# The adaLN condition product of the first block: all of it on TensorE, in four 32-column tiles of one chunk at once

## The chip, the cores and the metric

One core of a Trainium2 chip runs the whole program. The metric is the device time of one launch in microseconds, the median over runs of the same program.

## The reference

The program computes two transformer blocks of two layers each, in float32, for one sequence of 256 tokens of width 1024. The change touches the first block only, and in it one line, the product that gives six vectors of 1024 numbers (shift, scale and gate for the mixer and for the mixture of experts) from one condition vector:

```python
cond = jax.nn.silu(c)                       # c: 1 x 1024
for l in range(2):
    mod = cond @ w_ada[l] + b_ada[l]        # w_ada[l]: 1024 x 6144, 25 MB
    shift1, scale1, gate1, shift2, scale2, gate2 = split(mod)
    h = x * (1 + scale1) + shift1
    y = token_mixer(h, ...)                 # w_in 1024 x 3840; attention of 8 heads; spatial gating; w_out
    x = layer_norm(ALPHA * x + gate1 * y)
    h = x * (1 + scale2) + shift2
    y = moe_ffn(h, ...)                     # 64 experts, top 8
    x = layer_norm(ALPHA * x + gate2 * y)
```

## The kernel before, in words

Each engine has its own program, written out by hand in the functions `sync`, `gpsimd`, `tensor`, `scalar` and `vector` of `first_block`; the order of the code is the order of the work, and semaphores join them. PSUM is handed out by `Banks`: `take` plans the users of each bank, `claim` makes TensorE wait until the bank's last user has freed it, `fill` and `read` signal and wait for a full bank, `evacuated` waits until it has been emptied.

`w_ada` of a layer is read in 12 chunks of 512 columns (`("ada", c)`, 2 MB each) and `w_in` in 8 chunks (`("in", c)`). After the first four ada chunks the list `stream` sets in which order they come through the four slots of `ringA`; `last_use` and `slot_free` say what SyncE waits for before it loads a slot again.

The twelve ada chunks are worked on in three ways.

- Chunks 0 to 3 (shift1, scale1) are needed first. TensorE multiplies them in `early_ada`: a weight of 32 equal columns of `cond`, one 512-column moving tile for each of the 8 row groups k, and chunk c goes to the PSUM partitions 32c to 32c+31. In layer 0 chunk after chunk, as they land; for layer 1 row group after row group, at the end of layer 0. ScalarE copies the bank to `ada_rows`, TensorE turns it into columns (L744), VectorE adds the bias in `take_early` (L1305, L1309).
- Chunks 4 to 7 are summed by VectorE in `sum_chunk` (L1294, L1297: 8 instructions of 128x512 for a chunk), in between its work on gating and softmax.
- Chunks 8 to 11 are summed by GpSimd (L650, L653, L654: 15 instructions for a chunk), and only after them does GpSimd issue the loads of the first layer norm's parameters (L660, `f_lnp`).
- For each of the chunks 4 to 11 TensorE makes columns of the sums with four one-column products in `ada_columns` (L864). They stand between `gate_columns` and the scores of the attention heads, at the places that `beside` names.

The mixer in TensorE's order: products with `w_in` for q, kv, u, v (L893), four `gate_columns` (L772), small transposes (L907, L917), the spatial product (L926), then nine rounds over the heads: scores (L943), the transposes of the probabilities (L952), and in every second round the product with v (L962); rounds 1 to 4 carry a `gate_columns` ahead of the scores. In between VectorE and ScalarE do the softmax (L1417 to L1427). Then come the transposes of the gated branch (L754) and the two branch products (L981).

Of the kernel before, what the change touches and what calls it, by code (L numbers as in the profile page):

```python
# [20 lines left out]
P = 128  # L21
D = 1024
S = 256
DT = D // P
MT = S // P
DEPTH = 2
# [153 lines left out]
def first_block(nc, a, x_tok, consts):  # L180

    with ExitStack() as ctx:
# [42 lines left out]
        def part(n):  # L225
# [43 lines left out]
        ada_rows = hid_high[:, 0, :]  # L269
# [7 lines left out]
        sums = hid_high  # L277

        late_sums, late_part = [lnp[:, h, :].rearrange("p (b c) -> p b c", b=2) for h in range(2)]
# [6 lines left out]
                 "b_slot3", "early_summed", "late_summed", "early_used", "late_used", "pool_steps", "ada_used", "mod_ready",  # L286
# [14 lines left out]
        early_summed, late_summed = each["early_summed"], each["late_summed"]  # L301
        early_used, late_used = each["early_used"], each["late_used"]
# [25 lines left out]
        def plan(l):  # L328
# [10 lines left out]
            banks.take("rest ada", 1)  # L339
            for g in range(4):  # L340
                banks.take(("gates", g), (0, 2, 3, 0)[g])
            for g in range(2):
                banks.take(("wsT", g), 4 + g)
# [4 lines left out]
            for h in range(QH + 1):  # L348
                if 1 <= h <= 4:
                    banks.take(("gates", 3 + h), 0)  # L350
                if h < QH:
                    banks.take(("score", h), 4 + h % 2)
                if h:
                    banks.take(("probT", h - 1), 6 + (h - 1) % 2)
                    if h % 2:
                        banks.take(("oT", h // 2), 2 + (h // 2) % 2)
            for g in range(2):
# [56 lines left out]
        def columns(b):  # L414
# [8 lines left out]
        stream += [("in", 0), ("ada", 8), ("in", 1), ("in", 2), ("in", 3), ("ada", 9), ("in", 4), ("ada", 4),  # L423
                   ("in", 5), ("ada", 5), ("ada", 10), ("in", 6), ("ada", 6), ("in", 7), ("ada", 7), ("ada", 11)]
# [8 lines left out]
        last_use |= {a_in[4 + c]: ("gates", 2 * c + 1) for c in range(4)}  # L433
        last_use |= {a_wa: ("branch", DT - 1), a_wb: ("branch", DT - 1), a_out: ("out", 0, 1),
# [10 lines left out]

        def sums_free(eng, c):

            if c >= 2 * third + 2:
                eng.wait_ge(late_used, c - 2 - 2 * third + 1)
            elif third + 2 <= c < 2 * third:  # L450
                eng.wait_ge(early_used, c - third - 1)
# [26 lines left out]
        def sync(sp):  # L478
            for l in range(DEPTH):
                banks = layer_banks[l]  # L480
                def slot_free(n):
# [3 lines left out]
                    elif old >= third:  # L485
                        c = stream[old][1]
                        sp.wait_ge(late_summed if c >= 2 * third else early_summed, c % third + 1)
# [140 lines left out]
        def gpsimd(pool):  # L628
            for l in range(DEPTH):
# [13 lines left out]
                pool.wait_ge(cond_ready, 1)  # L643
                for c in range(2 * third, n_ada):
                    n = a_ada[c]
                    a_filled(pool, n, l)
                    sums_free(pool, c)

                    w, out, engine = rows8(slotA(n)), late_sums[:, c % 2, :], nc.gpsimd
                    step(engine.tensor_scalar(out, w[:, 0, :], cond[:, 0:1], None, ALU.mult))  # L650
                    for k in range(1, DT):
                        part_ = late_part[:, k % 2, :]
                        step(engine.tensor_scalar(part_, w[:, k, :], cond[:, k:k + 1], None, ALU.mult))  # L653
                        last = engine.tensor_tensor(out, out, part_, ALU.add)  # L654
                        if k < DT - 1:
                            step(last)
                    last.then_inc(late_summed, 1)
                banks.read(pool, "rest ada")
# [58 lines left out]
        def tensor(pe):  # L717
# [6 lines left out]
            def early_ada(l):  # L724

                ps = banks.claim(pe, ("ada rows", l))
                if l:
                    for c in range(third):
                        pe.wait_ge(ada_landed[c], 32 * l + 32)
                steps = [(c, k) for k in range(DT) for c in range(third)] if l else \  # L730
                    [(c, k) for c in range(third) for k in range(DT)]
                for c, k in steps:
                    if l == k == 0:
                        pe.wait_ge(ada_landed[c], 32)
                    last = mm(ps[32 * c:32 * c + 32, :], cond[:, k:k + 1].broadcast_to([P, 32]), ada_place(l, c)[:, k, :],
                              start=(k == 0), stop=(k == DT - 1))
                    if c < third - 1 and k == DT - 1:
# [4 lines left out]
                ps = banks.claim(pe, ("ada cols", l))  # L742
                for t in range(4):
                    last = turn(ps[:, t * P:(t + 1) * P], ada_rows[:, t * P:(t + 1) * P], ident[:, :])  # L744
                banks.fill(last, ("ada cols", l))
# [100 lines left out]
            for l in range(DEPTH):  # L846
# [8 lines left out]
                def ada_columns(c):  # L855

                    if c == 2 * third:
                        banks.claim(pe, "rest ada")
                    ps = banks.t[banks.uses["rest ada"][0]]
                    late = c >= 2 * third  # L860
                    pe.wait_ge(late_summed if late else early_summed, c % third + 1)
                    for t in range(4):
                        col = 4 * (c - third) + t
# [2252 lines left out]
```

## Time and profile before

| | before |
|---|---|
| time, median of 3 runs | 3819.32 us (3819.1 to 3820.02) |
| the profiled execution's own time | 3822.81 us |
| its span | 3820.9 us |
| mean granted TensorE clock | 0.924 |
| busy: PE, DVE, ACT, POOL | 3397.0, 1660.0, 829.7, 602.2 us |
| mean DMA rate | 209 GB/s |

The first block's layer 0 lasts from the start to about 959 us, and its mixer to about 290 us; layer 1's mixer lies between 959 and 1206 us. PE is TensorE's matmul stream, PEld its weight loads, DVE VectorE, ACT ScalarE, POOL GpSimd, SP SyncE. A float32 matmul instruction is two records in the trace, so `x64` of L735 is 32 matmul instructions.

### The profile page before, as it was taken

What the parts mean: (1) busy time and instruction counts of PE and PEld (TensorE: products, weight loads), DVE (VectorE), ACT (ScalarE), POOL (GpSimd) and SP (SyncE); (2) the same over time, 40 slices, a digit from 0 to 9 for tenths busy, and PEclk for the clock granted to TensorE, in tenths of its full rate; (3) what the DMA queues carried; (4) which work ended last, traced back from release to release, by engine and by line L of the source; (5) the groups of instructions that cost most, each with busy time, mean ns of one, the idle gap of its engine ahead of it and who ended that gap; (6) DMA issues with size and microseconds to landing.
All of it is one profiled execution on the core that took longest, in us unless ns stands there. A gap on an engine that the chain in (4) does not pass through costs nothing.

```text
span 3820.9 us, 45626 instructions
## 1 busy us (share of the span) xinstructions
PE 3397.0 (89%) x18903; PEld 2369.8 (62%) x18903; DVE 1660.0 (43%) x2757; ACT 829.7 (22%) x1162; POOL 602.2 (16%) x556
## 2 busy tenths in 40 slices
PE   7988999996978899999498878878989986988799
PEld 3755343332656343333398768776989885878498
DVE  1424333334434333332645564543545456554454
ACT  1211111110130111111233421212333343211132
POOL 4501333331630233333100000000000000000000
PEclk9988999998978999999699979988999997899899
DMA  8546999998744999999653300013555430010452
GB/s 283 202 170 272 394 385 389 385 383 337 265 168 175 376 388 381 381 385 384 245 195 112 127 23 18 27 67 109 196 175 181 150 127 23 1 45 23 143 183 94
DMA packets 305399, 799.21 MB, mean 209 GB/s; under 512 B 57030, under 2 KB 155868, under 8 KB 251308
## 3 DMA queue, kind: packets, MB, share of 16 engines
q1 hardware_dynamic: 245804, 727.16, 50.5%
q0 software_dynamic: 58848, 67.05, 5.3%
q8 instruction: 152, 2.49, 0.3%
q10 hardware_dynamic: 544, 2.10, 0.1%
q14 instruction: 51, 0.42, 0.0%
HBM read 989.01 MB, written 53.48 MB: 273 GB/s over the span
## 4 chain that ended last, share of the span: by engine, by line
PE 83%; DVE 10%; DMA 2%; ACT 2%; issue 2%; SPq 0%; POOL 0%; DVEq 0%; POOLq 0%; ACTq 0%
PE f_bank L811 17%; PE s_bank L2091 14%; PE f_bank L832 8%; PE s_bank L2128 6%; PE f_bank L772 4%; PE f_bank L893 3%; PE s_bank L2287 2%; PE s_bank L2171 2%; PE f_bank L792 2%; PE s_bank L2078 2%; PE s_bank L2302 2%; PE s_bank L2159 2%; PE s_bank L2398 2%; PE s_bank L2297 2%; PE f_bank L981 2%
## 5 line engine op out<-in xcount | busy, mean ns | idle before, releaser
L811 PE MATMUL f_bank<-f_ringA,f_arena 128*64 128x512 f32 x3072 | 685.5, 599 | 15.0 <-DMA f_ringA<-in_w_up,f_chosen 14.9
L811 PEld LDWEIGHTS f_bank<-f_ringA,f_arena 128*64 128x64 f32 x3072 | 216.1, 138 | 404.1 <-issue 402.8
L2091 PE MATMUL s_bank<-s_hT_high_parts,s_highA_parts 128*128 128x256 f32 x1408 | 403.2, 286 | 25.6 <-DVE s_hT_parts L2647 25.6
L2091 PE MATMUL s_bank<-s_hT_parts,s_highA_parts 128*128 128x256 f32 x1408 | 402.6, 286 | 0.0
L2091 PE MATMUL s_bank<-s_hT_high_parts,s_ringA_parts 128*128 128x256 f32 x1408 | 402.4, 286 | 0.0
L832 PE MATMUL f_bank<-f_ringB,f_arena 128*64 128x512 f32 x1536 | 346.1, 592 | 2.1 <-DVE f_arena L1598 2.1
L1583 DVE TENSOR_TENSOR f_arena<-f_arena,f_bank 128x256 f32<-128x256 f32 x96 | 58.8, 613 | 589.6 <-ACT f_arena L1193 589.6
L2091 PEld LDWEIGHTS s_bank<-s_hT_high_parts,s_highA_parts 128*128 128x128 f32 x1408 | 274.7, 195 | 28.3 <-issue 26.9
L1114 ACT ACTIVATE f_arena<-f_bank 128x512 f32<-128x512 f32 (+1 forms) x266 | 144.8, 583 | 608.8 <-PE f_bank L792 277.2
L2091 PEld LDWEIGHTS s_bank<-s_hT_parts,s_highA_parts 128*128 128x128 f32 x1408 | 274.8, 195 | 1.4
L2091 PEld LDWEIGHTS s_bank<-s_hT_high_parts,s_ringA_parts 128*128 128x128 f32 x1408 | 274.5, 195 | 0.0
L832 PEld LDWEIGHTS f_bank<-f_ringB,f_arena 128*64 128x64 f32 x1536 | 111.5, 137 | 219.4 <-issue 216.8
L2426 ACT ACTIVATE s_arena<-s_bank 128x512 f32<-128x512 f32 (+1 forms) x232 | 125.8, 553 | 469.5 <-PE s_bank L2287 271.9
L2656 DVE TENSOR_TENSOR s_ringA_parts<-s_ringA,s_highA_parts 128x4096 fp32r<-128x4096 f32 x44 | 194.7, 4425 | 46.8 <-ACT s_highA_parts L2438 46.8
L1592 DVE TENSOR_TENSOR f_arena<-f_bank,f_gate_b 128x512 f32<-128x512 f32 x192 | 132.9, 692 | 173.8 <-PE f_bank L832 158.1
L2668 DVE TENSOR_TENSOR s_ringB_parts<-s_arena,s_highB_parts 128x2048 fp32r<-128x2048 f32 x44 | 100.8, 2292 | 193.2 <-ACT s_highB_parts L2448 193.1
L1193 ACT ACTIVATE f_arena<-f_bank 128x256 f32<-128x256 f32 x96 | 36.9, 385 | 655.3 <-PE f_bank L811 655.3
L2448 ACT ACTIVATE s_highB_parts<-s_arena 128x2048 fp32r<-128x2048 f32 x44 | 84.3, 1915 | 385.5 <-PE s_bank L2128 382.8
L2438 ACT ACTIVATE s_highA_parts<-s_ringA 128x4096 fp32r<-128x4096 f32 x44 | 159.0, 3615 | 13.7 <-PE s_bank L2091 13.7
L772 PE MATMUL f_bank<-f_hT,f_ringA 128*128 128x256 f32 x640 | 155.9, 407 | 2.7 <-ACT f_arena L1114 2.7
L2026 POOL DMA_DIRECT2D s_w<-in_decay_w x2 | 1.6, 794 | 964.8 <-SPq L2014 964.8
L772 PEld LDWEIGHTS f_bank<-f_hT,f_ringA 128*128 128x128 f32 x640 | 130.4, 206 | 27.0 <-ACT f_arena L1114 4.2
(420 smaller groups left out, 5807.7 us busy)
## 6 DMA issues: line engine op xcount, KB each, us to landing
f_ringA<-in_w_gate SPq DMA_DIRECT2D x128, 1024.0 KB
f_ringA<-in_w_up SPq DMA_DIRECT2D x128, 1024.0 KB
f_ringB<-in_w_down SPq DMA_DIRECT2D x128, 1024.0 KB
s_ringA<-in_ffn_in SPq DMA_DIRECT2D x88, 1024.0 KB, 7.7
f_ringA<-in_w_ada SPq DMA_DIRECT2D x46, 1024.0 KB, 13.2
s_arena<-in_ffn_out SPq DMA_DIRECT2D x44, 1024.0 KB, 6.5
s_ringA<-in_w_in SPq DMA_DIRECT2D x40, 1024.0 KB, 6.2
f_ringA<-in_w_in SPq DMA_DIRECT2D x28, 1024.0 KB, 13.1
```

The source lines that it names most:

```text
L772: last = mm(ps[:, t * S:(t + 1) * S], w[:, k, t * P:(t + 1) * P], hT[:, k, :], start=(k == 0), stop=(k == DT - 1))
L811: last = mm(ps[j * CAP:(j + 1) * CAP, :].rearrange("p (h c) -> p h c", h=2), picked[:, b % 2, k, j * CAP:(j + 1) * CAP], gu[j][:, :, k, :] ...
L832: last = mm(ps[j * CAP:(j + 1) * CAP, :], hidT[:, k, j * CAP:(j + 1) * CAP], wd[j][:, k, n * 512:(n + 1) * 512], start=(k == 0), stop=(k = ...
L893: last = mm(ps[:, 0:width], hT[:, k, m * P:(m + 1) * P], w[:, k, 0:width], start=(k == 0), stop=(k == DT - 1))
L1114: banks.free(f(dst, view(banks.read(act, key)), func), key)
L1592: banks.free(tt(y_tok[:, (b - 1) % 3, n, :], ps[:, :], gate_b[:, n * 512:(n + 1) * 512], ALU.mult), key)
L2091: last = mm(ps[:, t * S:(t + 1) * S], parts_of(wx[:, k, cs_]), parts_of(hx[:, k, :]), start=(k == 0 and x == 0), stop=(k == DT - 1 and x = ...
L2128: last = mm(banks.t[2 * m + n][:, :], parts_of(hx[:, r % 2, o:o + P]), parts_of(wx[:, k, n * 512:(n + 1) * 512]), start=(r == 0 and k == 0 ...
L2426: banks.free(f(dst, view_(banks.read(act, key)), func, **kw), key)
L2438: f(parts_of(highA[:, s % 2, :]), slotA(n), ACT.Copy).then_inc(highA_ready, 1)
L2656: tt(parts_of(w), w, parts_of.value(highA[:, s % 2, :]), ALU.subtract).then_inc(lowA_ready, 1)
L2668: tt(parts_of(w), w, parts_of.value(highB[:, s % 2, :]), ALU.subtract).then_inc(lowB_ready, 1)
```

## The change

All twelve chunks go to TensorE, and inside a chunk the columns are split in four: tile t takes the columns 128t to 128t+127 of the chunk and writes the PSUM partitions 32t to 32t+31. One function, `condition`, does this for a chunk; it issues 32 matmul instructions (8 row groups times 4 tiles) of 32 weight columns and 128 moving columns. Chunk i of a group of four writes the bank columns 128i to 128i+127. `sum_chunk`, `ada_columns`, GpSimd's loop and their semaphores are gone. The eight later chunks are worked on in `rest_chunk`: one behind each of q, kv, u, v, one behind gates 1 and 3, and one in each of the rounds 5 and 6 of the heads. ScalarE copies each group of four from its bank (`rest rows`), TensorE turns them behind the heads (`ada_turned`), VectorE adds the biases in two parts (`take_mod(0)`, `take_mod(1)`). `stream` now alternates `in` and `ada` chunks, the order of the ada chunks being 8, 9, 10, 11, 4, 5, 6, 7. At the end of layer 0 `take_early(1)` now stands ahead of the final norm, on VectorE and on ScalarE alike.

```diff
-        stream += [("in", 0), ("ada", 8), ("in", 1), ("in", 2), ("in", 3), ("ada", 9), ("in", 4), ("ada", 4),
-                   ("in", 5), ("ada", 5), ("ada", 10), ("in", 6), ("ada", 6), ("in", 7), ("ada", 7), ("ada", 11)]
+        rest = [8, 9, 10, 11, 4, 5, 6, 7]
+        stream += [x for c in range(n_in) for x in (("in", c), ("ada", rest[c]))]
...
                 step = Chain(pool, pool_steps)
-                pool.wait_ge(cond_ready, 1)
-                for c in range(2 * third, n_ada):
...
-                banks.read(pool, "rest ada")
                 for half, name in enumerate(("ln1_g", "ln1_b")):
                     pool.dma_start(lnp[:, half, :], on_all(a[name][l])).then_inc(ln1_landed, 16)
...
-                for c, k in steps:
-                    if l == k == 0:
-                        pe.wait_ge(ada_landed[c], 32)
-                    last = mm(ps[32 * c:32 * c + 32, :], cond[:, k:k + 1].broadcast_to([P, 32]), ada_place(l, c)[:, k, :],
-                              start=(k == 0), stop=(k == DT - 1))
+                for c in range(third):
+                    pe.wait_ge(ada_landed[c], 32 * l + 32)
+                    last = condition(ps, c, ada_place(l, c))
...
+            def condition(ps, i, w):
+
+                for k in range(DT):
+                    for t in range(4):
+                        last = mm(ps[32 * t:32 * t + 32, i * P:(i + 1) * P], cond[:, k:k + 1].broadcast_to([P, 32]),
+                                  w[:, k, t * P:(t + 1) * P], start=(k == 0), stop=(k == DT - 1))
+                return last
+
+            def ada_turned(key, n):
+
+                ps = banks.claim(pe, key)
+                for i in range(4):
+                    last = turn(ps[:, i * P:(i + 1) * P], ada_rows[n][:, i * P:(i + 1) * P], ident[:, :])
+                banks.fill(last, key)
...
-                def ada_columns(c):
...
+                def rest_chunk(i):
+
+                    key, n = ("rest rows", i // 4), a_ada[rest[i]]
+                    ps = banks.t[banks.uses[key][0]] if i % 4 else banks.claim(pe, key)
+                    landed(n)
+                    last = condition(ps, i % 4, rows8(slotA(n)))
+                    if i % 4 == 3:
+                        banks.fill(last, key)
+                    else:
+                        last.then_inc(rest_used, 1)
...
                         banks.fill(last, (name, m))
+                    rest_chunk(c)
                 for g in range(4):
                     gate_columns(g)
-                    if g == 1:
-                        ada_columns(8)
-                ada_columns(4)
+                    if g % 2:
+                        rest_chunk(4 + g // 2)
...
-                beside = {0: [9], 1: [5], 3: [6], 4: [10], 5: [7], 8: [11]}
+                beside = {5: 6, 6: 7}
...
+                for n in range(2):
+                    banks.evacuated(pe, ("rest rows", n))
+                    ada_turned(("rest cols", n), n)
                 pe.wait_ge(gated_ready, MT)
...
-                norm_x(4, ln2_landed, 2, y_sum)
                 if l + 1 < DEPTH:
                     take_early(l + 1)
+                norm_x(4, ln2_landed, 2, y_sum)
```

On TensorE (PE), at the head of layer 0's products with `w_in`, these are the rows of before, from q to u (L893 is the product, `f_a_slot` the landing of a ring slot, 128x512 the output of a matmul):

```order
L893 MATMUL f_bank<-f_ringA,f_hT 128x512 [waits f_bank_freed1]
L893 MATMUL f_bank<-f_ringA,f_hT 128x512 x7
L893 MATMUL f_bank<-f_ringA,f_hT 128x256 [waits f_bank_freed2,f_a_slot2]
L893 MATMUL f_bank<-f_ringA,f_hT 128x256 x7
L893 MATMUL f_bank<-f_ringA,f_hT 128x256 [waits f_bank_freed3]
L893 MATMUL f_bank<-f_ringA,f_hT 128x256 x7
L893 MATMUL f_bank<-f_ringA,f_hT 128x512 [waits f_bank_freed0,f_a_slot3]
```

The same place after the change (L870 is the product, L718 the line of `condition`):

```order
L870 MATMUL f_bank<-f_ringA,f_hT 128x512 [waits f_bank_freed1]
L870 MATMUL f_bank<-f_ringA,f_hT 128x512 x7
L718 MATMUL f_bank<-f_ringA,f_cond 32x128 [waits f_a_slot1,f_bank_freed4]
L718 MATMUL f_bank<-f_ringA,f_cond 32x128 x31
L870 MATMUL f_bank<-f_ringA,f_hT 128x256 [waits f_bank_freed2,f_a_slot2]
L870 MATMUL f_bank<-f_ringA,f_hT 128x256 x7
L870 MATMUL f_bank<-f_ringA,f_hT 128x256 [waits f_bank_freed3]
L870 MATMUL f_bank<-f_ringA,f_hT 128x256 x7
L718 MATMUL f_bank<-f_ringA,f_cond 32x128 [waits f_a_slot3]
L718 MATMUL f_bank<-f_ringA,f_cond 32x128 x31
L870 MATMUL f_bank<-f_ringA,f_hT 128x512 [waits f_bank_freed0,f_a_slot0]
```

A chunk of 32 matmul instructions now stands behind each product, and the slots that the products wait for have moved by the chunks between them.

On the same engine, round 5 of the heads before (L864 is `ada_columns`, L943 the scores, L952 the transposes of the probabilities):

```order
L864 MATMUL f_bank<-f_one,f_hid_high 128x1 [waits f_early_summed]
L864 MATMUL f_bank<-f_one,f_hid_high 128x1 x3
L943 MATMUL f_bank<-f_arena 128x256 [waits f_bank_freed5]
L943 MATMUL f_bank<-f_arena 128x256
L952 MATMUL f_bank<-ident,f_arena 128x128 [waits f_bank_freed6,f_prob_ready]
L952 MATMUL f_bank<-ident,f_arena 128x128 x3
L943 MATMUL f_bank<-f_arena 128x256 [waits f_bank_freed4,f_bank_freed6]
```

and after the change, rounds 5 and 6 (L920 the scores, L929 the transposes):

```order
L718 MATMUL f_bank<-f_ringA,f_cond 32x128 [waits f_a_slot1]
L718 MATMUL f_bank<-f_ringA,f_cond 32x128 x31
L920 MATMUL f_bank<-f_arena 128x256 [waits f_bank_freed5]
L920 MATMUL f_bank<-f_arena 128x256
L929 MATMUL f_bank<-ident,f_arena 128x128 [waits f_bank_freed6,f_prob_ready]
L929 MATMUL f_bank<-ident,f_arena 128x128 x3
L718 MATMUL f_bank<-f_ringA,f_cond 32x128 [waits f_a_slot3,f_bank_freed6]
L718 MATMUL f_bank<-f_ringA,f_cond 32x128 x31
L920 MATMUL f_bank<-f_arena 128x256 [waits f_bank_freed4]
```

Four one-column products have become 32 matmul instructions, in two neighbouring rounds; the other rounds lose theirs. On GpSimd (POOL) the summing loop is gone, so that the layer norm's loads now stand directly behind the parameter loads (L625):

```order
L625 DMA f_rw<-in_router_w 128x8x64
L625 DMA f_rbias<-in_router_bias 128x64
L637 DMA f_lnp<-in_ln_g 128x1024
L637 DMA f_lnp<-in_ln_b 128x1024
L640 DMA f_lnp<-in_ln_g 128x1024 [waits f_x_ready]
```

Nothing is waited for ahead of L637 any more.

## Rows read from the trace of the kernel before

**Rows 1.** Chain that ended last, 40 to 163 us: start, us, engine and line
```profile
44.26 0.60 ACT f_hid_high L1114
...
48.42 51.22 PE f_bank L893 x128
...
113.46 0.79 PE f_bank L864 x8
...
134.71 0.84 PE f_bank L864 x8
...
158.87 1.07 PE f_bank L943 x4
...
161.63 0.67 PE f_bank L952 x4
```

**Rows 2.** The same chain, rounds 5 to 8 of the heads and the mixer's end
```profile
194.79 1.80 PE f_bank L864 x8
196.59 2.01 PE f_bank L943 x4
...
215.14 1.86 PE f_bank L864 x8
...
220.62 1.91 PE f_bank L754 x8
```

**Rows 3.** PE's waits in layer 0, 48.4 to 223.4 us: total, times, longest
```profile
PE f_bank L952 <- DVE f_arena L1427: 12.7, 7, 2.3
```

**Rows 4.** PE's waits in layer 1, 964 to 1137 us
```profile
PE f_bank L952 <- DVE f_arena L1427: 15.5, 7, 3.0
```

**Rows 5.** Timeline, end of layer 0: early_ada(1), slow clock and then full
```profile
920.58 0.18 PEld L735 LDWEIGHTS f_bank<-f_ringA,f_cond 128*32 128x32 f32 x4 [6.88 <-issue]
920.61 1.07 PE L735 MATMUL f_bank<-f_ringA,f_cond 128*32 128x512 f32 x3 [6.03 <-DMA f_ringA<-in_w_ada]
```

**Rows 6.** The same timeline, 924.7 to 925.5 us
```profile
924.74 0.61 PE L735 MATMUL f_bank<-f_ringA,f_cond 128*32 128x512 f32 x3
...
925.17 0.61 PE L735 MATMUL f_bank<-f_ringA,f_cond 128*32 128x512 f32 x3
```

**Rows 7.** Timeline, second block: two 64-column tiles with 128 moving columns
```profile
2517.08 0.66 PE L2332 MATMUL s_bank<-s_arena 128*64 128x128 f32 x8
```

**Rows 8.** Timeline, second block: the tile shape changes and changes back
```profile
2396.27 0.66 PE L2373 MATMUL s_bank<-s_arena 128*128 128x64 f32 x4
2396.86 0.43 PE L2378 MATMUL s_bank<-s_arena 128*64 128x128 f32 x2
2397.22 0.66 PE L2373 MATMUL s_bank<-s_arena 128*128 128x64 f32 x4
```

**Rows 9.** Windows: stretch, us, busy and count of PE, PEld, DVE, ACT, POOL, PEclk, DMA
```profile
194.80:223.40 28.60, 19.86 (x68) 12.87 (x69) 5.77 (x20) 8.02 (x22) 1.17 (x2) 0.50 0.53 191
```

**Rows 10.** The same view, two shorter stretches
```profile
50.90:54.30 3.40, 3.40 (x5) 1.35 (x4) 0.00 (x0) 0.00 (x0) 3.22 (x3) 0.51 0.89 326
54.30:64.70 10.40, 10.40 (x26) 4.58 (x25) 0.00 (x0) 0.60 (x1) 9.76 (x8) 1.00 0.02 6
```

**Rows 11.** SyncE's issues, timeline from 8 us
```profile
28.71 0.93 SPq L528 DMA_DIRECT2D f_ringA<-in_w_in  x2
...
39.07 27.16 SPq L495 DMA_DIRECT2D f_ringA<-in_w_in  x6
```

**Rows 12.** Line 511, the two halves of layer 0's ada chunk 3: ns min/median/max, starts
```profile
L511 SPq DMA_DIRECT2D f_ringA<-in_w_ada x2: 2584/2585/2586, 18.9 to 21.5; - x2
...
DMA to landing us min/median/max: 14.4/14.4/14.4
```

**Rows 13.** DMA issues, 0 to 260 us: count, KB each, us to landing
```profile
f_lnp<-in_ln_g POOLq DMA_DIRECT2D x1, 512.0 KB, 4.0
```

**Rows 14.** Timeline, end of layer 0: VectorE's last steps
```profile
948.68 2.47 DVE L1264 BATCH_NORM_STATS2 f_stats<-f_arena 128x6 f32<-128x512 f32 x4
...
958.51 0.19 DVE L1305 TENSOR_TENSOR f_mod<-f_bank,f_cols 128x16 f32<-128x16 f32 x1
```

More of the change, by code:

```diff
@@ L338, in plan @@
                 banks.take(key, n % 4)
-            banks.take("rest ada", 1)
+            banks.take(("rest rows", 0), 4)
             for g in range(4):
                 banks.take(("gates", g), (0, 2, 3, 0)[g])
+            banks.take(("rest rows", 1), 1)
             for g in range(2):
@@ L433, in first_block @@
         last_use |= {a_in[4 + c]: ("gates", 2 * c + 1) for c in range(4)}
+        last_use |= {a_ada[rest[4 * n + 3]]: ("rest rows", n) for n in range(2)}
         last_use |= {a_wa: ("branch", DT - 1), a_wb: ("branch", DT - 1), a_out: ("out", 0, 1),
@@ L741, in early_ada @@
                 pe.nop().then_inc(ada_used, 1)
[L742 to L745, printed above, removed]
+                ada_turned(("ada cols", l), 0)
+            def condition(ps, i, w):
[9 more added lines that the diff above has]
+                banks.fill(last, key)
             def to_features(name, src, n_banks):
@@ L852, in tensor @@
                 to_features("xT", x_tok, 4)
-                def ada_columns(c):
[L857 to L863, printed above, removed]
-                        last = mm(ps[:, col:col + 1], (late_sums if late else sums)[:, c % 2, t * P:(t + 1) * P],
-                                  one[:, :], start=True, stop=True)
-                    if c == n_ada - 1:
-                        banks.fill(last, "rest ada")
+                def rest_chunk(i):
[5 more added lines that the diff above has]
+                        banks.fill(last, key)
                     else:
-                        last.then_inc(late_used if late else early_used, 1)
+                        last.then_inc(rest_used, 1)
                 def gate_columns(g):
@@ L936, in tensor @@
                         gate_columns(3 + h)
-                    for c in beside.get(h, []):
-                        ada_columns(c)
+                    if h in beside:
+                        rest_chunk(beside[h])
                     if h < QH:
@@ L1126, in scalar @@
                     f(cond[:, :], cols[:, MODS + SG:ROWS], ACT.Silu).then_inc(cond_ready, 1)
-                    take(("ada rows", 0), ada_rows, lambda ps: ps[:, :])
+                    take(("ada rows", 0), ada_rows[0], lambda ps: ps[:, :])
                 act.wait_ge(early_mod, l + 1)
@@ L1138, in scalar @@
                         take((name, m), p_tok[:, m, c0:c0 + SGU], lambda ps: ps[:, :], ACT.Gelu)
+                take(("rest rows", 0), ada_rows[0], lambda ps: ps[:, :])
                 roots(2, MT)
@@ L1168, in scalar @@
                             take(("oT", g // 2), oaT[:, g // 2, :], lambda ps: ps[:, 0:S])
+                    if h == QH - 1:
+                        take(("rest rows", 1), ada_rows[1], lambda ps: ps[:, :])
                 for g in range(2):
@@ L1321, in vector, with take_mod @@
+                def take_early(l):
+                    take_conditions(("ada cols", l), l, 0, early_mod, l + 1)
+                def take_mod(n):
+                    take_conditions(("rest cols", n), l, rest[4 * n], mod_ready, n + 1)
                 if l == 0:
@@ L1429, in vector @@
                         last.then_inc(prob_ready, 1)
-                take_mod()
+                for n in range(2):
+                    take_mod(n)
                 for g in range(8):
```

90 lines of the change are left out of this document (23 added, 67 removed).

## The prediction

> **What bounds the kernel now.** I read the chain that ended last first, for the stretch of the mixer, because the change lives there. The reader is to see that from 48.42 us on the chain is almost all PE: q, kv, u and v in one piece of 51.22 us, then the gates, and every `ada_columns` (L864) stands on it, 0.79 us each where the clock is full, 0.84 us once [rows 1], 1.80 and 1.86 us where it is low [rows 2]. No step of that stretch waits for a DMA, for GpSimd's sums or for VectorE's sums. So the 64 VectorE instructions and 120 GpSimd instructions of the sums buy nothing directly by going; they were hidden under PE. Next the waits of PE: all that VectorE costs the chain is the softmax in the heads, 7 waits of 12.7 us in layer 0 [rows 3] and 15.5 us in layer 1 [rows 4]. Then the windows, for the clock: from 194.8 to 223.4 us PE is busy 19.86 of 28.60 us and the granted clock is 0.50 [rows 9], that is 1.2 GHz of 2.4. Last the DMA queue of the start, because there the first chunks come straight from memory.
>
> **The price of one chunk.** The new form, 32 weight columns and 128 moving columns in four tiles, is not in the trace. A chunk is 32 instructions, 64 records, or 16 passes of four tiles. The nearest rows are those of `early_ada(1)`, which has the same tiles with 512 columns: all four weight loads and the first three matmuls start within 0.03 us of each other [rows 5], and at full clock the next four come 0.43 us later [rows 6]. A quarter of the columns is 0.107 us for a pass, if nothing else sets the pace. Two rows say that nothing does. Two 64-column tiles with 128 moving columns run in pairs: eight records span 0.66 us, the last of which is one record's own 0.3 us, so a pair comes every 0.11 us [rows 7]. And the seven instructions of [rows 5] are handed out within 0.03 us of the end of a wait, faster than the 8 in 0.107 us that a pass asks for. So 16 passes are 1.7 us. The array must change its tile shape and change back: 4 records of full width start 0.59 us before two of half width, which take 0.36 us to the next [rows 8]; 6 records at 0.11 us would take 0.66 us, so both changes cost 0.29 us. **A chunk is 2.0 us at full clock, and 16 x 0.213 + 0.3 = 3.7 us at the low one.** The bounds: 1.7 us below (no cost of the changes). Above, tiles that overlap only in pairs make 32 x 0.11 + 0.29 = 3.8 us, and tiles that don't overlap 64 x 0.11 + 0.29 = 7.3 us. I take 2.0 because the row with the same four tiles is the nearest.
>
> **The sum for the mixer, per layer.** All of it lies on PE, which nothing covers.
> - Added: the chunks behind q, kv, u, v and gates 1 and 3, 6 x 2.0 = 12.0 us. The chunks in rounds 5 and 6 fall where the clock is low, 2 x 3.7 = 7.4 us. Eight transposes behind the heads, priced by the same eight in L754 at 1.91 us [rows 2], less for a full clock: 1.8 us. Together 21.2 us.
> - Removed: the eight L864 groups, 5 x 0.79 + 0.84 [rows 1] + 1.80 + 1.86 [rows 2] = 8.45 us. Layer 1 has the same eight durations.
> - VectorE is freed of `sum_chunk`, and of GpSimd beside it. An undisturbed softmax wait, from the end of the scores at 159.94 to the transposes at 161.63 us, is 1.69 us [rows 1], 11.8 us for seven; the seven waits are 12.7 and 15.5 us [rows 3, 4]. That gives 0.9 us in layer 0 and 3.7 in layer 1.
> - The clock. A chunk and its scores are some 5.7 us of PE without a pause, in a stretch where before the longest was 1.80 + 2.01 us [rows 2]. Elsewhere such unbroken work brings the clock back: it is 0.51 over 50.9 to 54.3 us, busy throughout, and 1.00 after [rows 10]. I take 1.6 us of gain a layer for pieces of rounds 5 to 7 that then run at 2.4 GHz.
> - ScalarE's two copies (0.60 us each, as in [rows 1]) and VectorE's second `take_mod` are hidden: the first copy stands ahead of `roots(2)`, whose variance is ready later; the second ends while PE makes the last heads' transposes.
> - SyncE: the eight ada slots are now freed by PE itself, right behind the product. Behind q the order asks for ada 9 and `in` 2 one place later than PE frees the slot; its two halves take 5.2 us at the pace of [rows 12] and about 3 us of issue and latency (an estimate), so it lands some 8.2 us after q ends; it is wanted after two chunks and kv, which is a seventh of the 51.22 us [rows 1], 2.0 + 7.3 + 2.0 = 11.3 us. The slack of 3 us is thin.
>
> Layer 0: 21.2 - 8.45 - 0.9 - 1.6 = +10.3 us. Layer 1: 21.2 - 8.45 - 3.7 - 1.6 = +7.5 us.
>
> **The start of layer 0.** Before, `early_ada(0)` is paced by PE: SyncE can refill slot 0 at 28.71 and slot 2 at 39.07 us [rows 11], 5.18 us a chunk, and the bank is taken at 44.26 us [rows 1]. The last half of chunk 3 is issued at 21.5 us and lands 14.4 us later, at 35.9 us [rows 12]. After, a chunk takes less than its load, so DMA paces it. But GpSimd's two layer norm loads of 512 KB [rows 13] now go out at the start; at the 1024 KB in 2.58 us of the ring's own loads [rows 12] that is 2.6 us more in front of chunk 3, so 38.5 us. With pauses between the chunks the clock will be mostly low: 3.7 us, and the bank is full at 42.2 us instead of 44.2. A slow turn gives 0.4 back: **-1.6 us**. The bounds are -6 us (loads share nothing, full clock) and 0.
>
> **The end of layer 0.** `early_ada(1)` still starts with the landing at 920.6 us [rows 5] and needs 4 x 2.0 us, more at first; VectorE sums until 948.68 us [rows 14], so 18 us of cover. `take_early` is 0.4 us of VectorE ahead of the norm instead of behind it (958.51 us, [rows 14]): no change.
>
> **Sum.** 10.3 + 7.5 - 1.6 = +16.2 us. The profiled execution (3822.81 us, span 3820.9) is 3.5 us above the median of the runs; the sum is a difference, so I put it on the median: 3819.3 + 16 = **3835 us**.
>
> **Rivals.**
> - *The clock decides it the other way (12%).* If the chunks in rounds 5 and 6 lift the clock and it stays up to the branch products, the 19.9 busy us of [rows 9] are nearly halved and the slow head of L981 too: 9 us a layer more than I count is the most, 3819.3 + 16 - 18 = 3817 us, not slower. From 8 us of it on, the change is no longer measurably slower. [...]
> - *The tiles overlap only in pairs, or the sequencer is the limit (12%).* Then 3.8 us a chunk: 12 x 1.8 = 22 us more, and with the low-clock chunks doubling too up to 34 us: 3857 to 3869 us. For it: [rows 7] shows no more than two tiles at 128 columns.
> - *They do not overlap at 128 columns (4%).* 5.3 us for each of 12 chunks, and 4 x 10 us at low clock: about 3935 us. The Trainium skill, "TensorE: Matmul & The Clock Gate", section "Back-to-back issue gap", gives a sustained stream of weight load and matmul pairs with 128 columns about 81 ns a matmul. By it, as an estimate, a chunk would be 5.2 us and the sum about 51 us, 3886 us. The L735 rows go against it, where three matmuls start in one 0.03 us.
> - *The ring falls behind (8%).* If the 3 us of slack do not hold, or the layer norm's loads push the chunks of layer 1 back by 2.6 us, PE waits for a slot once or twice a layer: 4 to 8 us more, 3841 us.
> - The sum as forecast has the rest, 64%, with its own range of 3828 to 3845 us.
>
> **How the numbers follow.** The range takes in the main case, the ring, half of the clock case and the lower part of the pair case: 3822 to 3860 us. A measurement of this kernel can tell about 0.2%, 7.6 us. Faster by more than that (below 3811.7) needs the whole of the clock case and the whole of the start's gain: 5%. Within it (to 3827): the weaker clock case and the lower tail of the main one, 13%. Slower: 82%.
>
> **What the profile after would show.** In layer 0, L718 groups of 64 records with about 2.0 us on the chain between the L870 groups, and no DMA wait ahead of them; more would speak for pairs or for the sequencer, and the spacing of the passes (0.107, 0.21 or 0.4 us) tells which. In rounds 5 and 6, L718 near 3.7 us with PEclk 0.50, or less with a higher clock. L929's waits for VectorE near 11.8 us in both layers. The bank of `early_ada(0)` taken near 42 us. GpSimd and VectorE without their sums, and no time gained from that but in the softmax waits. The prediction is wrong if a pass is not 0.107 us, or if the clock in rounds 5 to 8 is near 1.00.

## The result

| | before | after |
|---|---|---|
| time, median of 16 runs each, in turn on the same chips | 3822.06 us (3817.45 to 3831.20) | 3834.18 us (3826.24 to 3837.41) |
| ratio after / before | | 1.0027, 95% interval 1.002 to 1.0035 |
| the profiled execution, its span | 3822.81, 3820.9 us | 3837.41, 3835.5 us |

The changed kernel is slower by 0.27%, some 10 us by the ratio and 14.6 us by the two profiled spans; the profiled execution of the changed kernel, 3837.41 us, is the longest of its 16.

The page of the changed kernel, its first rows: busy time and share of the span by engine, and the number of instructions.

```profile
span 3835.5 us, 48032 instructions
PE 3399.6 (89%) x20199; PEld 2387.6 (62%) x20199; DVE 1588.1 (41%) x2697; ACT 831.0 (22%) x1166; POOL 419.1 (11%) x436
```

VectorE has 72 us less work and GpSimd 183 us less, PE 2.6 us more, and the kernel is slower: the two engines that were relieved were not the ones waited for.

The chain that ended last in the changed kernel, layer 0 (start, us, engine and line). L718 is `condition`, L870 the products with `w_in`, L754 the gates, L920 the scores, L726 the transposes that turn the chunks into columns, L961 the branch products.

```profile
28.57 14.45 DMA f_ringA<-in_w_ada
...
49.17 16.96 PE f_bank L870 x32
66.12 1.88 PE f_bank L718 x64
...
122.64 1.88 PE f_bank L718 x64
...
158.66 10.00 PE f_bank L754 x32
...
201.88 1.88 PE f_bank L718 x64
...
207.87 2.82 PE f_bank L718 x64
...
227.46 1.90 PE f_bank L726 x8
...
231.18 8.87 PE f_bank L961 x40
```

These rows answer to [rows 1] and [rows 2]: groups of 0.79 us are gone from the chain, and chunks of 1.88 us stand on it. The same view for layer 1: between q and v the chain leaves PE once, for a ring slot that SyncE could load only late, and the two chunks in the heads run for the most part at the low clock.

```profile
985.75 0.37 SPq L488
986.17 10.44 DMA f_ringA<-in_w_in
996.64 14.00 PE f_bank L870 x32
1010.65 1.88 PE f_bank L718 x64
...
1117.78 3.04 PE f_bank L718 x64
...
1125.38 3.64 PE f_bank L718 x64
```

Inside one chunk, PE's weight loads (timeline: start, us, group), the first of the eight later chunks of layer 0:

```profile
66.05 1.69 PEld L718 LDWEIGHTS f_bank<-f_ringA,f_cond 128*32 128x32 f32 x64 [0.76 <-issue]
```

64 records in 1.69 us, four in each 0.106 us: all four tiles run at once, as they did with 512 columns in [rows 5, 6]. PE's waits in the mixer (in all, times, longest) read the same in both layers, in place of 12.7 and 15.5 us in [rows 3, 4]:

```profile
PE f_bank L929 <- DVE f_arena L1391: 11.9, 7, 1.7
```

Three stretches of the windows view, laid out as in [rows 9]: one chunk, round 5, and from within round 6's chunk to the transposes behind round 8.

```profile
66.10:68.00 1.90, 1.90 (x66) 1.70 (x65) 0.00 (x0) 0.60 (x1) 0.00 (x0) 1.00 0.48 65
201.90:207.90 6.00, 3.61 (x76) 2.72 (x78) 1.54 (x5) 2.00 (x6) 0.00 (x0) 1.00 0.50 160
208.80:229.30 20.50, 15.03 (x85) 9.36 (x74) 4.22 (x15) 5.08 (x14) 0.00 (x0) 0.50 0.64 242
```

From round 6 on the clock is the 0.50 of before. Round 5 has 1.00, where before it had 0.50:

```profile
194.80:201.40 6.60, 4.90 (x16) 3.57 (x16) 1.54 (x5) 1.41 (x5) 0.00 (x0) 0.50 1.04 391
```

Where the 14.6 us of the spans lie is read best from five moments of each execution: the start of the q product and of the branch products in both layers, and the end. The table has the experiments too, since their verdicts rest on it; "mixer" is the time from q to the branch products.

| us | q, layer 0 | branch | mixer 0 | q, layer 1 | branch | mixer 1 | end |
|---|---|---|---|---|---|---|---|
| before | 48.4 | 223.4 | 175.0 | 964.5 | 1137.5 | 173.0 | 3820.9 |
| after | 49.2 | 231.2 | 182.0 | 970.2 | 1149.1 | 178.9 | 3835.5 |
| e1_norm_loads_late | 42.9 | 224.2 | 181.3 | 963.7 | 1142.4 | 178.7 | 3822.0 |
| e2_one_row_group | 48.1 | 216.1 | 168.0 | 948.2 | 1120.1 | 171.9 | 3786.2 |
| e3_one_tile | 49.5 | 274.2 | 224.7 | 1012.4 | 1230.1 | 217.7 | 3914.2 |
| e4_in_the_waits | 49.0 | 206.5 | 157.6 | 945.1 | 1100.4 | 155.3 | 3782.3 |
| e5_waits_and_loads | 45.8 | 203.4 | 157.6 | 942.3 | 1097.6 | 155.3 | 3779.3 |
| e6_one_chunk_ahead | 46.0 | 200.4 | 154.4 | 941.1 | 1095.0 | 153.9 | 3772.8 |
| e7_two_behind_scores | 49.0 | 220.7 | 171.7 | 963.3 | 1135.3 | 172.1 | 3815.2 |

Before to after: +0.8 us at the start, +7.0 in mixer 0, -2.1 from there to layer 1, +5.9 in mixer 1, +3.0 behind it. The change is expected to act on the first, second and fourth of these: 13.7 us. What lies between the mixers varies by as much in kernels that are alike there (739.0 to 742.6 us between after and e7_two_behind_scores), so I give it no cause.

### The profile page after: what moved, and what is told of

Its sections match the earlier page's. It is cut to its first block, busy times and chain, and to the rows that moved or that the text cites. A ratio compares the mean times of both kernels' runs of the same rounds, so it can differ in the third digit from the quotient of the medians.

```text
span 3835.5 us, 48032 instructions
## 1 busy us (share of the span) xinstructions
PE 3399.6 (89%) x20199; PEld 2387.6 (62%) x20199; DVE 1588.1 (41%) x2697; ACT 831.0 (22%) x1166; POOL 419.1 (11%) x436
## 4 chain that ended last, share of the span: by engine, by line
PE 82%; DVE 10%; DMA 3%; ACT 2%; issue 2%; SPq 1%; POOL 0%; DVEq 0%; POOLq 0%; ACTq 0%
PE f_bank L793 17%; PE s_bank L2056 13%; PE f_bank L814 8%; PE s_bank L2093 6%; PE f_bank L754 4%; PE f_bank L870 2%; PE s_bank L2252 2%; PE s_bank L2136 2%; PE s_bank L2043 2%; PE f_bank L774 2%; PE s_bank L2267 2%; PE s_bank L2124 2%; PE s_bank L2363 2%; PE s_bank L2262 2%; PE f_bank L961 1%
## 5 line engine op out<-in xcount | busy, mean ns | idle before, releaser
L2403 ACT ACTIVATE s_highA_parts<-s_ringA 128x4096 fp32r<-128x4096 f32 x44 | 158.9, 3611 | 13.7 <-PE s_bank L2056 13.7
L754 PE MATMUL f_bank<-f_hT,f_ringA 128*128 128x256 f32 x640 | 154.7, 405 | 2.7 <-ACT f_arena L1094 2.7
L754 PEld LDWEIGHTS f_bank<-f_hT,f_ringA 128*128 128x128 f32 x640 | 129.2, 204 | 25.7 <-ACT f_arena L1094 3.8
L2093 PE MATMUL s_bank<-s_highB_parts,s_hid_high_parts 128*128 128x512 f32 x352 | 137.5, 391 | 0.0
```

The costliest lines, as they stand in the source:

```text
L754: last = mm(ps[:, t * S:(t + 1) * S], w[:, k, t * P:(t + 1) * P], hT[:, k, :], start=(k == 0), stop=(k == DT - 1))
L2093: last = mm(banks.t[2 * m + n][:, :], parts_of(hx[:, r % 2, o:o + P]), parts_of(wx[:, k, n * 512:(n + 1) * 512]), start=(r == 0 and k == 0 ...
L2403: f(parts_of(highA[:, s % 2, :]), slotA(n), ACT.Copy).then_inc(highA_ready, 1)
```

## The experiments

The kernels are the changed one with the edit shown. Ratios are to before, measured in turn on the same chip.

### e1_norm_loads_late: the two layer norm loads leave the start

```diff
                 step = Chain(pool, pool_steps)
+                pool.wait_ge(vln_ready, 1)
                 for half, name in enumerate(("ln1_g", "ln1_b")):
                     pool.dma_start(lnp[:, half, :], on_all(a[name][l])).then_inc(ln1_landed, 16)
```

> The changed kernel, with GpSimd's two layer norm loads behind the spatial branch's norm instead of at the start. Theory (the loads hold up the start): ada chunk 3 lands near 36 us as before the change instead of 43.0 us, early_ada(0) is taken at 38.5 to 40 us instead of 45.1, and the products with w_in start near 43.5 us instead of 49.2: 5 to 6 us less than the changed kernel, ratio to the kernel before 1.001 to 1.002. Rival (the start is paced by something in the new form of early_ada, its many small matmuls): the start stays near 49 us and the ratio near 1.003.

Measured: 3825.74 us, ratio 1.0007, interval 0.9998 to 1.0016. The chain at the start, and the two loads in the view of DMA issues (count, KB each, us to landing):

```profile
21.52 15.18 DMA f_ringA<-in_w_ada
...
36.74 2.00 PE f_bank L719 x64
...
42.85 7.31 PE f_bank L871 x10
```

```profile
f_lnp<-in_ln_g POOLq DMA_DIRECT2D x1, 512.0 KB, 6.4
f_lnp<-in_ln_b POOLq DMA_DIRECT2D x1, 512.0 KB, 7.1
```

In the changed kernel the same two loads take

```profile
f_lnp<-in_ln_g POOLq DMA_DIRECT2D x1, 512.0 KB, 11.1
f_lnp<-in_ln_b POOLq DMA_DIRECT2D x1, 512.0 KB, 16.0
```

Ada chunk 3 lands at 36.70 us instead of 43.02, and the q product starts 6.3 us earlier, 5.6 us earlier than before the change. Both mixers keep their length within 0.7 us. So issuing the two loads where nothing is short brings back about three quarters of what the change lost, a little more than the theory's 1.001 to 1.002; the rival is out. But 6.3 us is what one pair of executions shows, and the landing varies. In the four other experiments that have the two loads at the start (e2, e3, e4, e7) chunk 3 lands at 40.6 to 41.8 us, and in the two others that have them late (e5, e6) at 37.5 and 37.7 us. The two loads thus cost its landing 3 to 6 us, 4.1 by the means of the five and the three. In those six the chunk itself then takes 3.3 to 3.7 us at the low clock, and not 2.00. Here is e7_two_behind_scores:

```profile
26.04 15.14 DMA f_ringA<-in_w_ada
...
41.22 3.69 PE f_bank L718 x64
```

What 1 MB costs shows in the windows of the start. Here is the changed kernel:

```profile
14.00:20.00 6.00, 0.28 (x2) 0.31 (x3) 0.00 (x0) 0.00 (x0) 0.00 (x0) 1.00 0.93 325
```

and here e1_norm_loads_late:

```profile
14.00:20.00 6.00, 4.01 (x21) 3.67 (x25) 0.00 (x0) 1.77 (x3) 0.00 (x0) 1.00 1.04 387
```

With the loads under way the queues move 325 GB/s where 387 are to be had, and from 4 to 14 us 240 against 262 GB/s. Their own 1.05 MB at 387 GB/s are 2.7 us, the lower rate over these 16 us is another 0.6 MB, 1.5 us. The 4.2 us together are the difference of the means; the 2 us that this pair has beyond them are no more than the five executions with the loads differ by among themselves.

### e2_one_row_group: one eighth of the later chunks' instructions

The eight later chunks are multiplied for the first of their eight row groups only; seven eighths of these sums are left out.

```diff
-            def condition(ps, i, w):
+            def condition(ps, i, w, groups=DT):
...
-                for k in range(DT):
+                for k in range(groups):
...
-                    last = condition(ps, i % 4, rows8(slotA(n)))
+                    last = condition(ps, i % 4, rows8(slotA(n)), 1)
```

> The changed kernel without seven of the eight row groups in each of the eight later chunks of a layer: a part of the sum is left out, and everything else, loads, tile changes, copies and transposes, stays. Theory (the chunks lie bare on TensorE): each chunk falls from 1.88 us to some 0.4 us, 16 of them give 23 us, 3811 us, ratio 0.997. Rival (the extra time comes from waits and from the clock, not from the products): under 10 us less than the changed kernel, ratio above 1.000.

Measured: 3791.80 us, ratio 0.9917, interval 0.9902 to 0.9933. The ratio overstates what the chunks cost: from the branch products of layer 0 to the q product of layer 1 it is 732.1 us instead of 739.0. The layers' values change with the sums left out, and with them, I take it, which experts are chosen; no run shows that this is the reason. The mixers are comparable. The chain of layer 0:

```profile
87.89 0.35 PE f_bank L718 x8
...
190.22 0.36 PE f_bank L718 x8
```

A chunk is 0.35 us where it was 1.88. Six times 1.53, 1.52 and 2.16 us make 12.9 us; mixer 0 is 14.0 us shorter, though u now waits 1.3 us for its ring slot. The chunks were on the path in full; some 2 us more come from the clock, which differs between the two executions. Mixer 1 is only 7.0 us shorter where its chunks are 14.6 us shorter, and PE's waits of layer 1 tell why:

```profile
PE f_bank L870 <- DMA f_ringA<-in_w_in: 3.0, 1, 3.0
```

The u product waits for its ring slot, and from q to the end of v it takes 56.3 us, as with whole chunks. The three shorter chunks in between should have saved 4.6 us; 3.0 of them are this wait, and the low clock that follows it takes the rest (the product behind the wait is 15.70 us long instead of 14.00). Another 2.9 us go to a lower clock in the heads, so scores of round 5 that take 2.01 us instead of 1.07. In layer 1 of the changed kernel the loads and PE are thus level at u: the two chunks ahead of it are 3.1 us shorter here, and the wait is 3.0. The slack that the prediction counted as 3 us is nil there, and by the same count 1.8 us in layer 0.

### e3_one_tile: the later chunks without the split

```diff
-                    last = condition(ps, i % 4, rows8(slotA(n)))
+                    w, j = rows8(slotA(n)), i % 4
+                    for k in range(DT):
+                        last = mm(ps[32 * j:32 * j + 32, :], cond[:, k:k + 1].broadcast_to([P, 32]), w[:, k, :],
+                                  start=(k == 0), stop=(k == DT - 1))
```

VectorE's bias addition, not shown, takes the columns in the order that this layout gives.

> The changed kernel with the eight later chunks in one 32-column tile of 512 moving columns each instead of four tiles of 128. Theory (four tiles run at once, a pass of 128 columns takes 0.107 us): a chunk takes 16 x 0.427 = 6.8 us in place of 1.7 us at full clock, 5.1 us more for 12 chunks and 5 to 9 more for the four in rounds 5 and 6, together 80 to 95 us: 3920 us, ratio 1.021 to 1.025. Rival (the small matmuls are limited by their number, so that four large ones in sequence cost about the same): ratio under 1.01.

Measured: 3911.44 us, ratio 1.0221, interval 1.0205 to 1.0238. The chain of layer 0, a chunk behind q and one in the heads (L844 is the product):

```profile
66.38 6.98 PE f_bank L844 x16
...
243.85 10.05 PE f_bank L844 x16
```

A chunk is 6.98 us in place of 1.88, a factor of 3.7 for a quarter of the instructions. Six times 5.10, 6.98 - 1.88 and 10.05 - 2.82 make 42.9 us, and mixer 0 is 42.7 us longer. The four tiles of the change do overlap as the prediction had it; the rivals that priced a chunk at 3.8 to 7.3 us are out.

### e7_two_behind_scores: the two chunks of the heads behind the scores instead of ahead

```diff
-                    if h in beside:
-                        rest_chunk(beside[h])
                     if h < QH:
...
                         banks.fill(last, ("score", h))
+                    if h in beside:
+                        rest_chunk(beside[h])
```

> The changed kernel with one thing moved: the seventh and eighth of the eight chunks, in rounds 5 and 6, stand behind the round's score products and ahead of the wait for VectorE's probabilities, and no longer ahead of the scores. All else as in the changed kernel. Theory (ahead of the scores a chunk delays the scores, which VectorE needs first, so all of its time is on the path; behind them it fills a wait): in each layer the 2.8 and 3.0 to 3.6 us of the two chunks come off, but no more than the waits of those two rounds, 1.7 us each: 3.4 us per layer, 5 to 7 us in all, 3827 to 3829 us beside 3834, ratio to before 1.0005 to 1.0015. Rival (PE is the bound of these rounds wherever the chunk stands, the waits only move to other rounds): within 1 us of the changed kernel, ratio 1.003. Second rival (it is the low clock in these rounds that costs, and the chunks only add to it): the chunks still run at half clock and take 2.8 to 3.6 us each, less than half of it hidden: 3831 to 3833 us.

Measured: 3817.30 us, ratio 0.9986, interval 0.9977 to 0.9995: this one move takes 0.4%, some 16 us, off the changed kernel and leaves it a little faster than before. The chain of layer 0:

```profile
196.37 2.00 PE f_bank L918 x4
198.37 3.57 PE f_bank L718 x64
...
204.43 1.88 PE f_bank L718 x64
```

and PE's waits, with two of the seven gone:

```profile
PE f_bank L929 <- DVE f_arena L1391: 8.5, 5, 1.7
```

The waits fell by the 3.4 us of the theory. But mixer 0 is 10.4 us shorter and mixer 1 6.9. Not all of the 10.4 belongs to the edit: from q to the end of round 4's product layer 0 takes 152.7 us in the changed kernel and 147.4 here, where nothing was moved. Those 5.4 us are the clock of two executions (two of the four gates ahead of the scores take 8.86 and 7.10 us instead of 10.00 and 8.54). From there to the branch products it is 29.3 us and 24.3: 5.0 us for the edit. Layer 1 is the cleaner case. It takes 147.6 us up to the same place in both, and round 5 begins so:

```profile
1110.85 2.00 PE f_bank L918 x4
1112.84 3.57 PE f_bank L718 x64
```

From there it is 31.3 us in the changed kernel and 24.5 here: 6.8 us for the edit. That is one and a half times to twice the waits. Nor did the chunks of layer 0 themselves become shorter (3.57 and 1.88 us, against 1.88 and 2.82). None of the three expectations has the size: the theory named the right place and left out what goes with it, the clock of the work around. From the chunk of round 5 on, in the windows:

```profile
199.00:206.00 7.00, 6.31 (x124) 5.12 (x120) 2.41 (x10) 2.22 (x8) 0.00 (x0) 0.78 0.42 134
206.00:213.00 7.00, 3.92 (x33) 2.26 (x26) 2.40 (x9) 3.29 (x10) 0.00 (x0) 0.95 1.03 399
```

In the changed kernel the granted clock is 0.50 throughout 208.8 to 229.3 us; here, where the two waits are filled with work, 0.78 and 0.95. Behind 213 us it is low again, 0.59 up to the branch products.

### e4_in_the_waits: all eight later chunks in the waits for the softmax

Each of the rounds 1 to 8 has one chunk behind its scores and ahead of the wait for the probabilities; none stands behind a product with `w_in` any more. The order of the loads follows the order of use.

```diff
-        stream += [x for c in range(n_in) for x in (("in", c), ("ada", rest[c]))]
+        stream += [("in", c) for c in range(7)] + [("ada", c) for c in rest[:2]] + [("in", 7)]
+        stream += [("ada", c) for c in rest[2:]]
...
                         banks.fill(last, ("score", h))
                     if h:
                         g = h - 1
+                        rest_chunk(g)
                         pe.wait_ge(prob_ready, g + 1)
```

> The changed kernel with all eight later chunks of a layer moved into rounds 1 to 8 of the heads, behind the scores and ahead of the wait for the probabilities; the order of the loads follows. Theory (TensorE waits 1.7 us for VectorE in each of rounds 1 to 7, and a chunk takes 1.9 us): seven chunks of a layer leave 0.2 us each on the chain, the eighth 1.9 us, so 13 to 15 us less per layer than the changed kernel, and the clock stays up in the last rounds for 2 to 5 us more: about 3802 us, ratio 0.993 to 0.997. Rival (the clock stays low there, so a chunk takes 3.7 us and sticks out by 2 us, or the ring cannot load four chunks in the last rounds): half of that or less, ratio 0.998 to 1.001.

Measured: 3788.56 us, ratio 0.9908, interval 0.9893 to 0.9923. The chain in the last rounds and up to the branch products (L957):

```profile
182.42 1.88 PE f_bank L719 x64
...
186.70 1.93 PE f_bank L719 x64
...
190.12 16.33 DMA f_ringA<-in_w_branch_b
```

Each of the eight chunks has the full clock, and no wait for VectorE's probabilities is left. The ratio is below the theory's 0.993: it had the waits, and too little for the clock. Mixer 0 is 24.5 us shorter than in the changed kernel. Of these, 11.9 us are the waits, and 1.0 us is that eight chunks take 15.0 instead of 16.0 us; 3.7 us of new waits for DMA stand against it (1.9 for an ada chunk and 1.8 for `w_branch_b`). Of the remaining 15 us, one is waits for ScalarE, and some 14 are what the same instructions gain from the higher clock (PE is busy 148.7 us of the mixer instead of 163.7, the chunks' 1.0 included): the gates of rounds 1 to 4 take 7.1 to 7.2 us each instead of 7.10, 10.00, 8.54 and 8.86. The last bound is new: `w_branch_b` lands 16.33 us after its issue, and PE waits for it. In layer 1 that wait is

```profile
PE f_bank L957 <- DMA f_ringA<-in_w_branch_b: 3.4, 1, 3.4
```

### e5_waits_and_loads: e4 and e1 together

> The kernel of e4_in_the_waits (all eight later chunks in rounds 1 to 8 of the softmax loop, in the wait for VectorE) with the two layer norm loads issued late, as in e1_norm_loads_late. Theory (the two loads hold up the first chunks, and the two edits touch different stretches): the q product starts near 43 us in place of 48.9, and every later stage as much earlier: about 3782 us, ratio to before 0.989 to 0.990. Rival (layer 0 is held by the data of the ring behind the start, so an earlier start turns into waits for it in the rounds, where branch_b already came 3 us late): q at 43, but the branch product still starts near 206, and the time stays near 3788 us, ratio 0.991.

Measured: 3783.75 us, ratio 0.9899, interval 0.9884 to 0.9914. The chain at the start:

```profile
22.62 14.90 DMA f_ringA<-in_w_ada
...
37.56 3.69 PE f_bank L720 x64
```

Ada chunk 3 lands at 37.52 us, 3.2 us ahead of e4_in_the_waits (40.69) and 5.5 ahead of the changed kernel. Its product takes 3.69 us in both experiments: the clock is low here, as the prediction had expected of the changed kernel, whose profiled execution then had 2.00. The q product gains 3.2 us over e4_in_the_waits and not 6. Nearly the whole of it, 3.1 us, reaches the branch products (203.4 against 206.5 us), so the rival that it would be lost in the ring is out; this rests on the two traces, for the intervals of the two ratios overlap.

### e6_one_chunk_ahead: the chunks one place earlier

The first chunk behind v, the others in rounds 1 to 7; otherwise e5_waits_and_loads.

```diff
+                rest_chunk(0)
                 for g in range(4):
                     gate_columns(g)
...
-                    if h:
-                        g = h - 1
-                        rest_chunk(g)
+                    if 1 <= h < QH:
+                        rest_chunk(h)
+                    if h:
+                        g = h - 1
```

> The kernel of e5_waits_and_loads, with the eight chunks one place earlier: the first behind the v product, the others in rounds 1 to 7, none in round 8; the order of the loads follows. Theory (the last bound of the mixer is branch_b, whose load is issued when the sixth of the eight chunks has been used, and lands some 3 us late): the load is issued one round, some 11 us, earlier, the wait of about 3 us goes, the chunk behind v costs 1.9 us on the path, and round 8 shows a softmax wait of about 1.7 us again: together 0 to 1 us per layer slower, no difference that the times can tell (ratio 0.989 to 0.991). Rival (it is the sum of bytes that bounds the last rounds, not when one load is issued): branch_b still lands late, nothing is gained for the 1.9 us and the 1.7 us, and the kernel is 5 to 7 us slower than e5_waits_and_loads.

Measured: 3773.06 us, ratio 0.9865, interval 0.9849 to 0.988: the best version, 1.35% under before. Its chain up to the branch products (L960):

```profile
181.65 1.93 PE f_bank L720 x64
...
183.60 0.37 SPq L489
...
184.01 16.27 DMA f_ringA<-in_w_branch_b
...
200.37 14.70 PE f_bank L960 x67
```

`w_branch_b` is issued 3 us earlier and lands 3 us earlier; it takes its 16.3 us as before, and PE still waits 1.7 and 1.6 us for it, as the rival had it. The time is another matter: the theory saw no difference and the rival a slower kernel, and it is faster than either. From 184.0 to 200.3 us the queues move 400 GB/s, so in these rounds it is bytes that bound the mixer. The lead is 3 us and not the 11 that I had expected: that is the length of a round with gates, and the load is released in a round without. The sixth chunk ends 2.0 us earlier, and SyncE's instruction ahead of the load takes 0.37 us instead of 1.56. I had also expected 1.7 us of wait in round 8, and none is there: round 8 has no scores, its probabilities are ready when PE comes, and the chunk that stood there in e5_waits_and_loads had filled no wait at all. The mixers are 3.2 and 1.4 us shorter than in e5_waits_and_loads; in both layers the wait of 1.7 to 1.8 us for an ada chunk is gone. The medians differ by more, 10.7 us, and the profiled spans by 6.5; some 4 us of the spans lie behind the second mixer and have no cause that I can show.

```profile
184.00:200.30 16.30, 11.96 (x182) 8.66 (x180) 4.57 (x17) 7.65 (x18) 0.00 (x0) 1.00 1.03 400
```

## Why the prediction came out right

The forecast was 3835 us and slower; it is 3834.18 us by the median. The median of before was 2.7 us higher in these runs than in the three that the sum was put on, so the change itself is smaller than forecast: 10.3 us by the ratio and 14.6 us by the spans, against 16.2. That 3835 is met so closely is in part luck: the two mixers were forecast at +17.8 us and are +12.9, the start at -1.6 and is +0.8, and what lies between and behind the mixers, forecast at nothing, adds 0.9 in these spans. The direction and its cause, chunks that nothing covers on PE, are what the runs bear out. By its steps:

- **The price of one chunk.** 2.0 us forecast, 1.88 measured, eleven times on the two chains at the full clock. The tile shape changes cost about 0.19 us together, not 0.29. Right, from the row with the same tiles. The rule named there, from the Trainium skill ("TensorE: Matmul & The Clock Gate", "Back-to-back issue gap"), would as an estimate have made 5.2 us of it; the trace does not agree for four column tiles, where a weight load and a matmul come every 0.026 us together. (The rival's 51 us are what such chunks add to the sum, and not the sum: 3886 is 3835 and 51.)
- **Added in the mixer.** 21.2 us forecast. Measured: six times 1.88, then 1.88 and 2.82 in layer 0, 3.04 and 3.64 in layer 1, and 1.90 for the transposes: 17.9 and 19.9 us. The over-sized term is the two chunks at the low clock, 7.4 us forecast against 4.7 and 6.7: the clock was not low for the whole of each.
- **VectorE's waits.** 11.8 us forecast, 11.9 measured in both layers.
- **The clock.** 1.6 us of gain a layer. Taking the terms as measured, layer 0 is 17.9 - 8.45 - 0.8 = +8.6 us against +7.0 of the table, layer 1 19.9 - 8.45 - 3.6 = +7.8 us against +5.9: the rest is 1.6 and 1.9 us, the forecast's size. The gain at the place that the forecast named is there. In layer 0 round 5 stood at 1.00 instead of 0.50: its scores take 1.07 us instead of 2.01 and its transposes 0.67 instead of 1.13, together 1.4. In layer 1 the scores and transposes of rounds 5 and 6 give 1.7. Small gains and losses elsewhere, up to 2.3 us in one piece (q to v in layer 1), nearly cancel; that is luck.
- **The ring.** The slack was called thin; in layer 1 there was none. The slot of u landed 10.9 us after the end of q, not 8.2, just as PE came for it, so at no measurable cost (e2_one_row_group shows it by what it could not gain).
- **The start of layer 0.** This step failed: -1.6 us forecast with bounds of -6 and 0, +0.8 measured. The wrong term is "2.6 us more in front of chunk 3", bytes over the ring's own rate. Chunk 3 landed at 43.02 us, not 38.5: 7.1 us behind the 35.9 us of [rows 12], and 6.3 us behind e1_norm_loads_late. A full clock (2.00 us for the chunk, not 3.7) gave part of it back. In the four other executions with this start it landed at 40.6 to 41.8 us, the chunk took 3.3 to 3.7 us as forecast, and q started at 48.1 to 49.5 us. So the term of 2.6 us was 3 to 6, and another 1 to 2 us of lateness stay without the two loads (36.7 to 37.7 us). The mechanism, loads that GpSimd's sums had kept out of the start, was right.
- **The end of layer 0.** No change forecast, -2.1 us measured from the branch products of layer 0 to q of layer 1. Kernels that are alike there differ by 3.6 us, so no run tells the two apart.
- **Relieving VectorE and GpSimd.** Nothing but the softmax waits, as forecast.
- **What no step asked** is where the chunks stand. The sum priced them as PE work that nothing covers, which was true of the places that the change chose. Seven waits of 1.7 us were in the same view; put into them the same chunks cost next to nothing (1.88 us each in place of 1.7 us of wait), and PE keeps its clock.

Of the rivals, the two on tiles fell with e3_one_tile. The one on the clock had its first half, 1.00 in round 5, and fell with the 0.50 from round 6 on. The ring's has its premise, a slack that is gone in layer 1, and not the waits that it priced.

## What to carry to other kernels

Work that moves from an idle engine to the one on the path costs its full time, unless it is put into a wait of that engine: look for the waits first, and place the work behind the instruction that the other engine needs and ahead of the wait for its answer. When a long piece of work is taken off a queue, read what stood behind it: it starts earlier, here two loads, in the one stretch where the DMA queues were the bound. A wait on PE costs more than its length where the clock falls with it: filling two waits of 1.7 us was worth 5.0 and 6.8 us in the two layers.

## What the runs showed of the hardware

Two broadcast loads of 512 KB each, issued beside the ring's loads, delayed these by 3 to 6 us (chunk 3 landed at 40.6 to 43.0 us in five executions with them, at 36.7 to 37.7 in three without), where the same bytes of the ring's own take 2.6 us. The rate from 14 to 20 us fell from 387 to 325 GB/s beside them in the changed kernel's execution, and to 346 GB/s in those of e4 and e7. Four column tiles with 128 moving columns overlap fully: 1.88 us for the chunk that takes 6.98 us as one tile of 512 columns. The heads' rounds, of which PE spent 5 to 8 at a granted clock of 0.50 before the change and 6 to 8 after it, run at 1.00 when each wait holds a chunk of 1.88 us: in e6_one_chunk_ahead PE is busy 28.63 of 30.00 us in the first of them.

```profile
130.00:160.00 30.00, 28.63 (x253) 23.42 (x253) 6.62 (x16) 12.72 (x23) 0.00 (x0) 1.00 0.37 133
```
